# Paged sample attention in a decoder step: two indexed transfers per sequence, four column groups of TensorE, and another order of the steps

### What does this kernel compute?

```python
def one_seq(args):
    ql, qr, cn, kn, pages = args
    past_c = cache_ckv[pages].reshape(-1, R)            # 2048 x 256
    past_k = cache_krope[pages].reshape(-1, QK_ROPE)    # 2048 x 64
    s_past = jnp.einsum('thr,lr->htl', ql, past_c) + jnp.einsum('thd,ld->htl', qr, past_k)
    s_new = jnp.einsum('thr,ur->htu', ql, cn) + jnp.einsum('thd,ud->htu', qr, kn)
    ...
    p = jax.nn.softmax(s, axis=-1).astype(cn.dtype)
    return jnp.einsum('htl,lr->thr', p[..., :L], past_c) + jnp.einsum('htu,ur->thr', p[..., L:], cn)
```

### What was edited?

The page table is loaded eight times, four bytes at a time, so that partition p holds the numbers of page p // 8 for all sequences; VectorE turns them into row numbers `idx` of runs of 16 positions (8 runs to a page). POOL then issues two indexed transfers per sequence: one brings to each partition a run of 16 latents (16 KB), one a run of 16 rotary keys (4 KB). Partition p of a buffer so holds 16 consecutive positions, and column block i the i-th position of each run.

TensorE's `turn` makes ten transposes: eight of latents, two of keys, two blocks at a time. A group has even its latents copied by ScalarE and its keys by VectorE, odd the other way round. All four groups are turned before `scores`, which multiplies them side by side in four column groups of 32 (8 queries padded with zeros in `qpad`), into one bank; the maximum, the exponential (`weights`) and the sum are taken over the 128 partitions of that bank, so each column group has its own maximum and sum. Four full transposes (`weigh`) turn the weights, and `values` again runs in four column groups, into `ol_all`. The next sequence's turns 0 and 1 are issued behind the values. The new positions' scores are multiplied for all sequences ahead of the first turn, and so is a doubling of the rotary queries (`dup`). After sequence 7 the groups are joined for all sequences at once: the maxima are compared, factors taken, and 2 products with the new latents and 16 with `ol_all` (weights of 128 columns) give the joined values. The loops are written out. SP no longer loads pages; the four weight slots of the output projection stand directly behind `kv_w_uv` in its queue.

The core of the diff:

```diff
+RUN = 16
+SUB = PAGE // RUN
...
-            def pages(seq, q):
-                sp.wait_ge(pages_used, T.at("seq", 1))
-                for p in range(NPG):
-                    v = sp.value_load(pt_sb[0:1, bass.ds(seq * NPG + p, 1)], min_val=0, max_val=top)
-                    sp.dma_start(pg[q][:, p, :], ckv_pages[:, bass.ds(v, 1), :].rearrange("p a r -> p (a r)")
-                                 ).then_inc(pages_in[q][2 * p // NPG], 16)
-                    sp.dma_start(pgk[q][:, p, :], kr_pages[:, bass.ds(v, 1), :].rearrange("p a r -> p (a r)")
-                                 ).then_inc(pages_in[q][2 * p // NPG], 16)
-                T.add("seq")
...
+            for r in range(SUB):
+                pool.dma_start(pt_sb[r:P:SUB, :], a["page_table"].rearrange("b n -> n b"),
+                               allow_slow_non_contiguous=True).then_inc(s_pt, 16)
+            pool.iota(lane[:], [[0, 1]], base=0, channel_multiplier=1).then_inc(lane_done, 1)
...
+            latent_runs = a["cache_ckv"].rearrange("n (s i) r -> (n s) (i r)", i=RUN)
+            rope_runs = a["cache_krope"].rearrange("n (s i) r -> (n s) (i r)", i=RUN)
+            def pages(b):
+                q = b % 2
+                if b >= 2:
+                    pool.wait_ge(pages_used, b - 1)
+                pool.indirect_dma_start(pg[q][:], None, latent_runs, bass.IndirectOffsetOnAxis(ap=idx[:, b:b + 1], axis=0)
+                                        ).then_inc(pages_in[q][0], 16)
+                pool.indirect_dma_start(pgk[q][:], None, rope_runs, bass.IndirectOffsetOnAxis(ap=idx[:, b:b + 1], axis=0)
+                                        ).then_inc(pages_in[q][1], 16)
+            pool.wait_ge(idx_ready, 1)
+            pool.wait_ge(lat_done, 2)
+            pages(0)
+            pool.wait_ge(o_read, H)
+            for b in range(1, NS):
+                pages(b)
...
+            pe.wait_ge(qd_ready, 1)
+            pe.matmul(ps[:, 3, 0:NS * H], dup[:], qrs[:].rearrange("p b h -> p (b h)"), start=True, stop=True
+                      ).then_inc(qd_made, 1)
+            for b in range(NS):
+                o = ps[0:H, 7, b:b + 1]
+                for r in range(RK):
+                    pe.matmul(o, ql[:, r, b, :], cnew[:, r, b:b + 1], start=(r == 0), stop=False)
+                mm = pe.matmul(o, qrs[:, b, :], kr2[0:ROPE, NP + b:NP + b + 1], start=False, stop=True)
+            mm.then_inc(new_mul, 1)
...
+            def turn(b, g):
+                q, n, bank = b % 2, 4 * b + g, 4 * (g % 2)
+                if g == 0:
+                    pe.wait_ge(pages_in[q][0], 16 * (b // 2 + 1))
+                    pe.wait_ge(pages_in[q][1], 16 * (b // 2 + 1))
+                if n >= 2:
+                    pe.wait_ge(ct_copied_a, n - 1)
+                    pe.wait_ge(ct_copied_d, n - 1)
                 for p in range(4):
                     for r in range(RK):
-                        pe.transpose(ps[:, b + r, p * P:(p + 1) * P], pg[q][:, 4 * g + p, r * P:(r + 1) * P], ident)
-                    mm = pe.transpose(ps[0:ROPE, b + 2, p * P:(p + 1) * P], pgk[q][:, 4 * g + p, :], ident)
+                        c = (4 * g + p) * KV + r * P
+                        pe.transpose(ps[:, bank + r, p * P:(p + 1) * P], pg[q][:, c:c + P], ident)
+                for p in range(2):
+                    c = (4 * g + 2 * p) * ROPE
+                    mm = pe.transpose(ps[:, bank + 2, p * P:(p + 1) * P], pgk[q][:, c:c + P], ident)
                 mm.then_inc(ct_t, 1)
...
+            def scores(b):
+                pe.wait_ge(qs_ready, b + 1)
+                pe.wait_ge(ct_copied_a, 4 * b + 4)
+                pe.wait_ge(ct_copied_d, 4 * b + 4)
+                if b:
+                    pe.wait_ge(exp_done, b)
+                for step in range(4):
+                    for g in range(CG):
+                        rows_g = slice(g * GW, (g + 1) * GW)
+                        if step < RK:
+                            o, k = ps[rows_g, 3, :], cts[:, g, step, :]
+                        else:
+                            o = ps[rows_g, 3, :].rearrange("p (a e n) -> p a e n", a=2, e=2)[:, :, step - RK, :]
+                            k = ctr[:, g, :].rearrange("p (a n) -> p a n", a=2)
+                        mm = pe.matmul(o, qpad[:, b % 2, step, :], k, start=(step == 0), stop=(step == 3),
+                                       tile_position=(0, g * GW))
+                mm.then_inc(sc_mul, 1)
+            def weigh(b):
+                pe.wait_ge(exp_done, b + 1)
+                if b:
+                    pe.wait_ge(ol_done, b)
+                else:
+                    pe.wait_ge(sel_ready, 1)
+                for c in range(4):
+                    mm = pe.transpose(ps[:, 7, c * P:(c + 1) * P], srow[:, c * P:(c + 1) * P], ident)
+                mm.then_inc(pts_t, 1)
+            def values(b):
+                pe.wait_ge(pts_copied, b + 1)
+                for c in range(4):
+                    for g in range(CG):
+                        p = 4 * g + c
+                        mm = pe.matmul(ps[g * GW:(g + 1) * GW, 7, 0:KV], pts[:, c, g * GW:(g + 1) * GW],
+                                       pg[b % 2][:, p * KV:(p + 1) * KV], start=(c == 0), stop=(c == 3),
+                                       tile_position=(0, g * GW))
+                mm.then_inc(pages_used, 1)
+            turn(0, 0)
+            turn(0, 1)
+            for b in range(NS):
+                turn(b, 2)
+                turn(b, 3)
+                scores(b)
+                weigh(b)
+                values(b)
+                if b + 1 < NS:
+                    turn(b + 1, 0)
+                    turn(b + 1, 1)
...
+            pe.transpose(ps[0:NS, 3, 0:P], smx[:], ident)
+            pe.transpose(ps[0:NS, 3, P:2 * P], ssum[:], ident)
+            pe.transpose(ps[0:NS, 3, 2 * P:2 * P + GW], snew[:], ident[0:GW, 0:GW]).then_inc(part_t, 1)
+            pe.wait_ge(wts_made, 1)
+            pe.transpose(ps[:, 2, 0:NS], den[:].rearrange("s g h -> s (g h)"), ident[0:NS, 0:NS]).then_inc(wts_t, 1)
+            pe.wait_ge(selw_done, 1)
+            pe.wait_ge(ol_done, NS)
+            for r in range(RK):
+                rp = slice(r * P, (r + 1) * P)
+                pe.matmul(ps[:, 6, r * 64:(r + 1) * 64], ckn[:, rp], wnz[:].rearrange("s b h -> s (b h)"),
+                          start=True, stop=False)
+                for b in range(NS):
+                    mm = pe.matmul(ps[:, 6, r * 64 + b * H:r * 64 + (b + 1) * H], ol_all[:, b, rp], selw[:, b, :],
+                                   start=False, stop=(b == NS - 1))
+            mm.then_inc(olt_done, 1)
...
+            def copy_pages(b, g):
+                bank = 4 * (g % 2)
+                act.wait_ge(ct_t, 4 * b + g + 1)
+                if g % 2 == 0:
+                    act.activation(cts[:, g, :, :], ps[:, bank:bank + 2, :], ACT.Copy).then_inc(ct_copied_a, 1)
+                else:
+                    act.activation(ctr[:, g, :], ps[:, bank + 2, 0:256], ACT.Copy).then_inc(ct_copied_a, 1)
...
+            def weights(b):
+                act.wait_ge(smax_done, b + 1)
+                act.activation(srow[:], ps[:, 3, :], ACT.Exp, bias=snb[:, b:b + 1], scale=SM_SCALE,
+                               accum_out=ssum[:, b:b + 1]).then_inc(exp_done, 1)
+            def weights_t(b):
+                act.wait_ge(pts_t, b + 1)
+                act.activation(pts[:].rearrange("p c n -> p (c n)"), ps[:, 7, :], ACT.Copy).then_inc(pts_copied, 1)
...
+            dve.tensor_reduce(sel[:], ident.rearrange("p (g h) -> p h g", g=CG)[:, 0:H, :], AX_X, ALU.add)
+            dve.wait_ge(s_pt, 16 * SUB)
+            dve.wait_ge(lane_done, 1)
+            link(dve.tensor_scalar(lane[:], lane[:], SUB - 1, None, ALU.bitwise_and))
+            link(dve.tensor_scalar(pt_sb[:], pt_sb[:], float(SUB), None, ALU.mult))
+            dve.tensor_tensor(idx[:], pt_sb[:], lane[:].broadcast_to([P, NS]), ALU.add).then_inc(idx_ready, 1)
...
+            link(dve.tensor_copy(dup[:].rearrange("p (a n) -> p a n", a=2),
+                                 ident[0:ROPE, 0:ROPE].unsqueeze(1).broadcast_to([ROPE, 2, ROPE])))
+            dve.sem_inc(qd_ready, 1)
+            link(dve.memset(qpad[:], 0.0))
+            link(dve.memset(snew[:], 0.0))
+            dve.wait_ge(qd_made, 1)
+            link(dve.tensor_copy(qdup[:].rearrange("p b h -> p (b h)"), ps[:, 3, 0:NS * H]))
+            dve.wait_ge(new_mul, 1)
+            dve.tensor_copy(snew[0:H, :], ps[0:H, 7, 0:NS]).then_inc(sel_ready, 1)
...
+            def copy_pages(b, g):
+                bank = 4 * (g % 2)
+                dve.wait_ge(ct_t, 4 * b + g + 1)
+                if g % 2 == 0:
+                    dve.tensor_copy(ctr[:, g, :], ps[:, bank + 2, 0:256]).then_inc(ct_copied_d, 1)
+                else:
+                    dve.tensor_copy(cts[:, g, :, :], ps[:, bank:bank + 2, :]).then_inc(ct_copied_d, 1)
+            def maxima(b):
+                dve.wait_ge(sc_mul, b + 1)
```

(65 more changed lines are left out.)

226 lines of the change are left out of this document (51 added, 175 removed).

### What did one profiled run look like?

The page is one execution under the profiler, slowest core; times in us unless marked ns, Lnnn a source line. Parts: engine busy times, 40 slices in busy tenths (PEclk is TensorE's granted clock), DMA queues, the critical chain, the costliest instruction groups (busy, mean ns, idle before and its releaser), DMA issues.

```text
span 2764.9 us, 47021 instructions
## 1 busy us (share of the span) xinstructions
PE 2513.7 (91%) x19722; PEld 2279.6 (82%) x19722; DVE 1114.6 (40%) x1854; ACT 709.9 (26%) x893; POOL 38.0 (1%) x64
## 2 busy tenths in 40 slices
PE   3999999899995989999969999987889989999997
PEld 2999998888894889999959999986653338999997
DVE  2433234445458443323363333354542223533333
ACT  2322122422222132212251212133342231311212
POOL 1000000000000000000000000000000000000000
PEclk7999999899997899999989999999999999999999
DMA  6453443333332244345315533211123322222321
GB/s 242 143 162 109 146 141 109 123 110 121 119 112 70 63 130 159 122 134 160 91 60 163 165 109 98 72 58 29 54 85 89 89 72 77 74 83 88 105 66 59
DMA packets 351094, 294.53 MB, mean 107 GB/s; under 512 B 35557, under 2 KB 326460, under 8 KB 350944
## 3 DMA queue, kind: packets, MB, share of 16 engines
q1 hardware_dynamic: 346016, 277.14, 32.8%
q0 software_dynamic: 4928, 15.30, 1.5%
HBM read 284.87 MB, written 7.51 MB: 106 GB/s over the span
## 4 chain that ended last, share of the span: by engine, by line
PE 84%; DVE 7%; ACT 3%; DMA 2%; issue 2%; SPq 1%; POOL 0%; DVEq 0%; ACTq 0%; POOLq 0%
PE ps L633 23%; PE ps L635 22%; PE ps L634 22%; PE ps L661 2%; PE ps L1182 2%; PE ps L875 2%; PE ps L1141 2%; DMA raw<-in_hg_w_in 1%; PE ps L1142 1%; ACT w_hi L1249 1%; DVE rstd L1690 1%; DVE rstd L1884 1%; PE ps L1115 1%; PE ps L1096 1%; PE ps L911 1%
## 5 line engine op out<-in xcount | busy, mean ns | idle before, releaser
L633 PE MATMUL ps<-hn_hi,w_hi 128*128 128x260 f32 x3680 | 1069.1, 291 | 53.9 <-DVE hn_lo L1706 47.1
L635 PE MATMUL ps<-hn_hi,w_lo 128*128 128x260 f32 x3680 | 1052.5, 286 | 0.0
L634 PE MATMUL ps<-hn_lo,w_hi 128*128 128x260 f32 x3680 | 1051.8, 286 | 0.0
L633 PEld LDWEIGHTS ps<-hn_hi,w_hi 128*128 128x128 f32 x3680 | 707.3, 192 | 79.7 <-issue 72.3
L634 PEld LDWEIGHTS ps<-hn_lo,w_hi 128*128 128x128 f32 x3680 | 707.0, 192 | 0.0
L635 PEld LDWEIGHTS ps<-hn_hi,w_lo 128*128 128x128 f32 x3680 | 706.9, 192 | 0.0
L1634 DVE TENSOR_TENSOR w_lo<-raw,w_hi 128x2048 fp32r<-128x2048 f32 (+5 forms) x200 | 381.4, 1908 | 436.1 <-ACT w_hi L1249 435.9
L1249 ACT ACTIVATE w_hi<-raw 128x2048 fp32r<-128x2048 f32 (+4 forms) x193 | 319.8, 1657 | 766.3 <-DMA raw<-in_w_ffn_gu 509.4
L633 PE MATMUL ps<-hid_hi,w_hi 128*128 128x260 f32 x1408 | 398.5, 283 | 0.0
L634 PE MATMUL ps<-hid_lo,w_hi 128*128 128x260 f32 x1408 | 398.2, 283 | 0.0
L635 PE MATMUL ps<-hid_hi,w_lo 128*128 128x260 f32 x1408 | 397.3, 282 | 0.0
(11 more groups left out here) (285 smaller groups left out, 2035.5 us busy)
## 6 DMA issues: line engine op xcount, KB each, us to landing
raw<-in_w_ffn_gu SPq DMA_DIRECT2D x176, 512.0 KB
raw<-in_w_ada SPq DMA_DIRECT2D x144, 512.0 KB
raw<-in_w_ffn_down SPq DMA_DIRECT2D x96, 384.0 KB
raw<-in_hg_w_in SPq DMA_DIRECT2D x32, 512.0 KB
pg<-in_cache_ckv SPq DMA_DIRECT2D x128, 128.0 KB, 2.0
raw<-in_w_ffn_down SPq DMA_DIRECT2D x32, 256.0 KB
raw<-in_kv_w_ada SPq DMA_DIRECT2D x16, 512.0 KB
ss<-in_state_hgrn POOLq DMA_DIRECT2D x8, 512.0 KB, 7.6
```

Source lines behind the costliest of these rows:

```text
L633: pe.matmul(out[:, t, :], wh, xh[:, c], start=start, stop=False)
L634: pe.matmul(out[:, t, :], wh, xl[:, c], start=False, stop=False)
L635: mm = pe.matmul(out[:, t, :], wl, xh[:, c], start=False, stop=stop)
```

### What were the times without the change?

| | |
|---|---|
| median of 3 runs | 2766.09 us (2763.79 to 2766.82) |
| the profiled execution | 2766.44 us, its span 2764.9 us |
| mean granted clock of TensorE | 0.953 of full speed |
| busy: TensorE, weight loads, VectorE, ScalarE, POOL | 91%, 82%, 40%, 26%, 1% of the span |
| DMA | 294.53 MB moved, 107 GB/s on average |

### Faster or slower?

Change in run time: -3.2%.

The changed kernel takes 2675.62 us (median of 4 runs, 2668.60 to 2681.70) where the kernel before took 2765.44 beside it: a ratio of 0.9675, with a 95% interval of 0.9654 to 0.9695. The forecast was 2675.0. The profiled execution took 2676.03 us with a span of 2674.5, at a mean granted clock of 0.948.

A forecast was written before the change was run, and what follows sets the result against it. TensorE was taken to set the pace, with SP's page transfers at almost the same period behind it. New stage terms sum to 145.7 us against 240.8; minus 4 at the start the gain is 91.1, 2766.1 becoming 2675 (range 2652 to 2712).

The forecast's parts named there:

- start of the stage to the first turn, clock's loss included: Start of the sample stage: first turn 5.9 us in, plus 1.5 us for a lowered clock.
- eight sequences, undisturbed: Sample stage: one chain of turns, scores, softmax and values per sequence, 14.5 us each, 116 us for eight.
- what falls of the clock add in them: In the sequences: four falls of TensorE's clock at 1.7 us each, 6.8 us; bounds 0 and 13.6.
- join: After the sequences: small VectorE steps, 36 records at 0.22 us and a split, 12.7 us; 8.8 at full clock.
- sample heads, cold: Sample heads behind the join: 48 records at 0.22 us instead of 7.8 us in all, 2.8 us more.
- page table: Kernel start: VectorE waits for eight transfers of small pieces and makes indices, 4 us of delay; bounds 0 and 14.4.
- rival 1: Sample stage: TensorE runs at 1.2 GHz through the turns, some 5 us more per sequence, total 2708; chance 0.12.
- The gather: POOL's two indexed transfers per sequence: 1 us of POOL, 7.1 to 8.6 us plus about 2 to land, hidden.
- rivals 2 and 3: Gather bounds the sequences: at 20 us each, 2708, chance 0.10; at 69 us each, some 3050, chance 0.03.
- The estimate of 21.8 us: Gather: POOL's cost per sequence at about 102 cycles per index and 1.2 GHz; the time would be near 2720.
- 5 us to spare: Gather: a buffer freed after one sequence's values is wanted 15.3 us later, so loading is hidden with 5 us left.
- column groups that take turns: Scores and values without overlapping groups: some 13.7 us more per sequence, ending near 2785; chance 0.01.

The follow-up runs named there:

- e4: Changed kernel with each column group running all its steps before the next, in scores and values: 2744.91 us, ratio 0.9929 to the kernel before.
- e6: Changed kernel with four extra unused 128x512 products on TensorE ahead of its wait for the joined weights: 2676.64 us, ratio 0.9683 to the kernel before.
- e7: Changed kernel with only turn 0 of the next sequence moved between weigh and values: 2666.26 us, ratio 0.9652 to the kernel before.
- e8: Changed kernel with e1, e6 and e7 together, and the new positions' products and dup made earlier: 2654.48 us, ratio 0.9608 to the kernel before.
- e9: e8 without the extra products of e6: 2654.69 us, ratio 0.9609 to the kernel before.
- e10: Changed kernel with only e1 and e7 together: 2660.04 us, ratio 0.9625 to the kernel before.
- e1: Changed kernel with VectorE's page-table wait and row-number steps moved behind the first normalisation: 2672.64 us, ratio 0.9663 to the kernel before.
- e3: Changed kernel with only the first two gathers, six sequences reusing those pages: 2676.00 us, ratio 0.9680 to the kernel before.
- e2: Changed kernel with the next sequence's turn 0 issued between scores and weigh, turn 1 between weigh and values: 2680.50 us, ratio 0.9702 to the kernel before.
- e5: Changed kernel with pages loaded by 32 plain SP transfers per sequence into the new layout, weights in SP's old queue order: 2804.26 us, ratio 1.0142 to the kernel before.

### Why the prediction held

Step by step, from the two traces:

| step | predicted, us | measured, us |
|---|---|---|
| start of the stage to the first turn, clock's loss included | 5.9 + 1.5 | 5.6, the clock's loss of it in the first turns |
| eight sequences, undisturbed | 8 x 14.5 = 116 | 8 x 14.41 = 115.3 |
| what falls of the clock add in them | 6.8 | 8.0 (123.3 less 115.3) |
| join | 12.7 | 13.6 |
| sample heads, cold | 2.8 | 3.1 (first product to the norm behind: 64.45 against 61.34) |
| page table | 4 | 5.0 (first FFN product 72.63 against 67.67) |
| gain | 91.1 | 90.4 between the spans; 89.8 between the medians |

The gain was forecast to less than a microsecond, and that closeness is luck in part. The start was reckoned 1.8 us too long and the sequences 0.7, the falls, the join, the heads and the table 3.4 too short together, and these errors nearly cancel. So do two stretches that the sum left alone: between the first FFN product and the stage the second trace is 1.8 us shorter, behind the heads' norm 1.8 longer.

**The sequence** is right in its parts, because each part had a row of its own kind. The copy of 128x1024 took 1.24 (reckoned 1.23), the scores 2.82 (2.75), the values 1.93 (1.84), the softmax 0.70 and 0.79. The adaLN rows were the right rows for the column groups, and e4 says what they rest on: neighbouring instructions for different groups. The Trainium skill, "TensorEngine Tiling (Array Packing)", section Tiling Modes, speaks of four independent tiles of 128x32; 2.82 us against 7.99 for the same products agree with that only where the groups alternate, step by step.

**The clock** fell four times inside the sequences, as reckoned, at 2069.5, 2086.5, 2131.0 and 2161.5, each time in the values or just as they begin, after TensorE had stood still for most of the softmax. The values of such a sequence took up to 3.43 us against 1.93, so a fall cost up to 1.5 there; with the slow first turns put on the four it is 2.0 each instead of 1.7. That there were just four is luck: the stage before, where the prediction counted four, has five (from 2099.4, 2157.4, 2188.2, 2246.2 and 2273.4), and e6, with the same sequences, has three. The turns ran at the full clock, which settles rival 1:

```profile
2103.43:2108.47 5.04, 4.93 (x40) 4.25 (x40) 2.50 (x4) 2.43 (x3) 1.89 (x2) 1.00 0.65 208
```

This is the window of one sequence's four turns, 40 transposes and nothing else on TensorE, at 1.00. By the Trainium skill, "TensorE: Matmul & The Clock Gate", Part 4, cited in the prediction, they would have run at 1.2 GHz; the trace disagrees. That a pause ahead of the values brings the falls is borne out by the traces with turn 0 in that pause: there the clock stays at 1.00 for 105 (e7), 85 (e8, e9) and 109 us (e10) on end, against 41 us at most in the change, e1 and e3 and 54 in e6. In e7, e8 and e9 it falls in the values of the last sequence, whose pause no turn fills. The pause isn't the whole cause: e8 and e9 have one more fall, near 2065, in the second sequence.

**The gather** was the least certain term and came out near the low bound: 0.94 us of POOL per transfer, 1.9 per sequence where 1 was taken, and 10.2 us from release to first turn where 9.1 to 10.6 follow from the reckoned 7.1 to 8.6 and 2. That is 7 ns per row number at most, and nothing like the 20 or 69 us per sequence of rivals 2 and 3. The estimate of 21.8 us from the Trainium skill, "GPSIMD Engine Reference", section 7, is not what POOL spends here either: 1.9 us. The slack of "5 us to spare" is 4.2. e3 confirms that it hides; e2 shows how near the edge it lies.

**The join and the table** were both short by about a microsecond. The join takes 4.5 us up to the first of its 36 records instead of 4.1, and the records 8.3 at 0.50 instead of 7.9. The reason given for the cold join, next to no work for 4 us before, is only part of it: in e6 the clock falls without that pause, and in the kernel before it fell at 2290.4, 2.8 us into the heads, with TensorE busy from their first product on. For the table the size was near but the reason wrong. The prediction put the delay on the transfers' small pieces; yet each of the eight lands 9.8 to 11.7 us after its issue, as the one of before did (10.7). What makes the last one late is POOL, which issues them one after the other, the first at 11.6 and the last at 15.3; with 11.7 us more that is 27.0, and VectorE's wait ends at 26.99.

**A size that was wrong** without touching the sum: "column groups that take turns would add some 13.7 us per sequence". They add 7.8 (e4), since the reckoning let no two groups overlap.

**Where the gain comes from** the sum could not say. With the groups in turn, the stage takes 206.8 us; with SP's loads, 263.5; with both new ways, 142.5; before, 241.0. So in this layout neither part does it alone: the groups without the gather lose 22 us in the stage, the gather without overlapping groups keeps 34 of the 98.5. The two limits had stood within a few per cent of each other, and most of the gain needs both lifted. Two things are not shown. The 34 us hold all the rest of the change too, the fewer transposes and the one softmax step per sequence among it, and no run parts them. And no run has column groups with pages loaded in the old layout, where a transfer reached 128 partitions and landed in 2.0 us.

What stays open: executions of the changed kernels lie up to 16 us apart (of the one before: 3 to 9). Between the first FFN product and the stage the profiled executions of these kernels, e5 aside, differ by up to 8 us (1973.6 in e9, 1981.8 in e6). TensorE ran about 164 us of that stretch at 0.50 in e9 and 191 in e6; the clock and the length go together, but that the one makes the other was not tried.

### What carries over to other kernels?

Two resources that pace a loop at almost the same period have to be lifted together: here one alone gave a third of the gain in the stage (e4) or a loss (e5). A long chain of handoffs can be summed to within a per cent (14.41 against 14.5) if each link has a row of its own shape; the falls of the clock, counted by likeness to the kernel before, stay the loosest term. When a buffer is refilled by a transfer, compare the time from release to first use with the time that the transfer needs, before work is moved ahead: here 14.4 us against 10.2 left room for one turn, not for two.

### What did the runs show of the hardware?

- A gather of 128 rows cost POOL 0.94 us (one took 2.75) and landed 9.0 us after its issue (median); in e5 SP came round its 32 plain transfers with page numbers read into registers in 31.2 us.
- Products in different column groups overlapped where they stood next to each other in the instruction order: 2.82 us when the groups alternate at every step, 7.99 when each group finishes first.
- A pause of TensorE in front of a block of products was dearer than its length. Filling 0.69 us of waiting with a transpose turn (e7) saved 0.75 us per sequence, and of the four falls of the granted clock one was left, behind the pause that stayed empty.
- The granted clock also fell without a pause: in the kernel before TensorE multiplied the sample heads, 8 columns at a time, from 2287.56 on without standing still, and the clock went from 1.00 to 0.50 at 2290.4; in e6 it did so at 2190, amid the like products of the join.
